# Gate products before up products, weights in 4 MB pieces, and a reordered last expert

### What is the reference?

```python
def run_block(args):
    idx_b, e = args
    xb = xpad[idx_b]
    hb = jax.nn.silu(xb @ w_gate[e]) * (xb @ w_up[e])
    return hb @ w_down[e]
...
h = h + hier_moe(...)
y_prompt = rmsnorm(h_p, g_final)[:, N_META:]
y_sample = rmsnorm(h_s, g_final)
```

### Which lines change?

Every expert now does all four quarters of the gate products, then all four of the up products. The gate strips are copied and turned after the first four steps (`turn_half(n, i, 0)`), Silu follows, and the up strips are copied and turned after the last (`turn_half(n, i, 1)`); the turned halves lie apart in the bank (`gate_up`). Each `wait_ge` count on `gu_copied` and `gu_turned` is doubled, and `weights_used` counts single pieces. The loads of the steady experts are three of 4 MB. The first expert's down products move behind the second expert's up products. In the last expert the naming and picking of the last rows (`take_rows`, `last_rows`) stand ahead of the third up piece, and the second tile's norm directly follows the first's. The prefetched pieces of the second expert are now its gate pieces 2 and 3 instead of one of gate and one of up. The removed lines of `expert` on TensorE are those of the function printed above.

```diff
...
 
         hn_rows = nc.dram_tensor("hn_rows", (TO, D), F32, kind="Internal").ap()
         def gate_up(i):
-            return ps[:, 1, 256 * (i % 2):256 * (i % 2) + 256].rearrange("p (k x t) -> p k x t", k=4, x=2)
+            return ps[:, 1, 256 * (i % 2):256 * (i % 2) + 256].rearrange("p (x k t) -> p x k t", x=2, k=4)
 
 
...
+            def expert_weights(e, base, pieces):
+
+                for j, c in pieces:
+                    name, at = ("w_gate", "w_up", "w_down")[j // 4], j % 4
+                    if base is None and j < 8:
+                        sp.dma_start(arena[:, 2048 * j:2048 * (j + 1)].rearrange("p (x n) -> p x n", x=4),
+                                     A[name][0, e].rearrange("(x b p) n -> p b x n", x=4, b=4)[:, at])\
+                            .then_inc(piece_loaded[j], 16)
                         continue
-                    sp.dma_start(arena[:, 2048 * j:2048 * (j + step)],
-                                 src[bass.ds(e, 1), :, 2048 * at:2048 * (at + step)].rearrange("e p n -> (e p) n"))\
+                    if base is not None:
+                        sp.wait_ge(weights_used, base + j + c)
+                    rows = A[name][0].rearrange("e (p k) n -> e p (k n)", p=128)
+                    sp.dma_start(arena[:, 2048 * j:2048 * (j + c)],
+                                 rows[bass.ds(e, 1), :, 2048 * at:2048 * (at + c)].rearrange("e p n -> (e p) n"))\
                         .then_inc(piece_loaded[j], 16)
 
+            WHOLE = [(0, 4), (4, 4), (8, 4)]
...
@@ -606,10 +600,9 @@
                     sp.wait_ge(mix_gla, 2 * (NCH - 1))
                     sp.wait_ge(states_stored, 32)
                 if i < 4:
-                    expert_weights(0, None, range(4 * i - 8, 4 * i - 4))
+                    expert_weights(0, None, [(j, 1) for j in range(4 * i - 8, 4 * i - 4)])
                 if i == 4:
-                    expert_weights(0, None, [8, 9])
-                    expert_weights(0, None, [10], True)
+                    expert_weights(0, None, [(8, 2), (10, 1)])
                 if i == 6:
                     sp.wait_ge(s_stored, 16)
...
-            expert_weights(1, 1, [0, 2, 4, 6, 5, 7], True)
-            sp.wait_ge(piece_loaded[1], 32)
-            sp.wait_ge(piece_loaded[3], 32)
-            expert_weights(2, 1, [1, 3], True)
-            expert_weights(2, 2, [0, 2], True)
-            expert_weights(2, 2, [4, 5, 6, 7])
+            sp.wait_ge(piece_loaded[2], 16)
+            sp.dma_start(next_second[0], A["w_gate"][0, 1].rearrange("(p k) n -> p (k n)", k=KT)[:, 4096:6144])\
+                .then_inc(piece_loaded[2], 16)
+            expert_weights(1, 0, [(0, 1), (1, 1), (4, 1), (5, 1), (6, 1), (7, 1)])
+            sp.wait_ge(piece_loaded[2], 32)
+            expert_weights(2, 0, [(2, 2)])
+            expert_weights(2, 8, [(0, 2), (4, 4)])
             sp.wait_ge(piece_loaded[8], 32)
-            sp.wait_ge(piece_loaded[10], 32)
-            expert_weights(2, 1, [8, 9, 10, 11])
+            expert_weights(2, 8, [(8, 4)])
             sp.wait_ge(small_done, 1)
             n_over = sp.value_load(novf[0:1, 0:1], min_val=0, max_val=NOP)
             with sp.Fori(3, NE - EPR) as e:
-                expert_weights(e, e, range(12))
+                expert_weights(e, 12 * e - 12, WHOLE)
             with sp.If(n_over > 0):
                 with sp.Fori(0, NOP) as o:
                     for i in range(EPR):
                         e = sp.value_load(ovexp[0:1, bass.ds(EPR * o + i, 1)], min_val=0, max_val=NE - 1)
-                        expert_weights(e, EPR * o + (NE - EPR + i), range(12))
+                        expert_weights(e, 12 * EPR * o + 12 * (NE - EPR + i - 1), WHOLE)
                 sp.nop()
             for i in range(EPR):
-                order = [0, 2, 1, 3, 4, 6, 5, 7, 8, 9, 10, 11] if i == EPR - 1 else range(12)
-                expert_weights(NE - EPR + i, EPR * n_over + (NE - EPR + i), order, i == EPR - 1)
+                pieces = [(0, 2), (2, 2)] + [(j, 1) for j in range(4, 12)] if i == EPR - 1 else WHOLE
+                expert_weights(NE - EPR + i, 12 * EPR * n_over + 12 * (NE - EPR + i - 1), pieces)
             outs = [A["y_prompt"][0, 0:128, :], A["y_prompt"][0, 128:256, :], A["y_sample"].rearrange("b t d -> (b t) d")]
             for t in range(3):
                 sp.wait_ge(fin_ready, t + 1)
...
@@ -1228,8 +1218,8 @@
                 n = EPR * m + i
                 if isinstance(n, int) and n == 0:
                     act.wait_ge(small_done, 1)
-                act.wait_ge(gu_turned, n + 1)
-                sc.activation(Hs, gate_up(i)[:, :, 0, :], ACT.Silu).then_inc(silu_ready, 1)
+                act.wait_ge(gu_turned, 2 * n + 1)
+                sc.activation(Hs, gate_up(i)[:, 0], ACT.Silu).then_inc(silu_ready, 1)
                 if last:
                     return
                 first = isinstance(m, int) and m == 0
@@ -1290,13 +1280,14 @@
             expert(m_last, 1, None)
             expert(m_last, 2, None, False, True)
             load_table(ACT.Sqrt)
-            for t in range(2):
-                token_square(t)
-                token_root(t)
-            token_square(2)
+            token_square(0)
+            token_root(0)
+            token_square(1)
             load_table(ACT.Silu)
             expert(m_last, 3, None, True)
             load_table(ACT.Sqrt)
+            token_root(1)
+            token_square(2)
             token_root(2)
             act.wait_ge(hsel_done, 1)
             sc.activation(hsel, ps[:, 6, :], ACT.Copy).then_inc(hsel_copied, 1)
...
+            dve.wait_ge(weights_used, 4)
+            ve.tensor_copy(hsel, ps[:, 0, :]).then_inc(gu_copied, 1)
             st(ve.tensor_copy(cnt, ps[:, 4, 3 * NE:4 * NE]))
             st.sync()
             st(ve.tensor_scalar(t32[0], cnt, 1.0, 1.0 / CAP, ALU.max, ALU.mult))
@@ -1902,13 +1895,17 @@
                     x_parts(inputs, xT2)
                     if sel is not None:
                         select(sel)
+                used = 12 * n - 4 if late else 12 * n
+                if not start:
+                    dve.wait_ge(weights_used, used + 4)
+                    ve.tensor_copy(GUs, ps[:, 0, :]).then_inc(gu_copied, 1)
                 if back:
                     add_part(m - 1, 0)
                     add_part(m - 1, 1)
                 if ending:
                     for x in range(4):
                         add_part(m, x)
-                dve.wait_ge(weights_used, 12 * n + 8)
+                dve.wait_ge(weights_used, used + 8)
...
                     add_part(m - 1, 2)
                     add_part(m - 1, 3)
                 dve.wait_ge(silu_ready, n + 1)
-                ve.tensor_tensor(HT, Hs, gate_up(i)[:, :, 1, :], ALU.mult)\
+                dve.wait_ge(gu_turned, 2 * n + 2)
+                ve.tensor_tensor(HT, Hs, gate_up(i)[:, 1], ALU.mult)\
                     .then_inc(hid_ready, 1)
                 if first and inputs is not None:
@@ -2032,9 +2030,13 @@
             expert(m_last, 2, None, None, slotp, True)
             n = EPR * m_last + (EPR - 1)
             for x in range(6):
+                if x == 4:
+                    dve.wait_ge(weights_used, 12 * n + 4)
+                    ve.tensor_copy(GUs, ps[:, 0, :]).then_inc(gu_copied, 1)
                 add_part(m_last, x, True)
             dve.wait_ge(gfin_ready, 4)
             last_norm(0)
+            last_norm(1)
             dve.wait_ge(rows_named, 2)
             ve.tensor_copy(wq, ps[:, 1, 1:2]).then_inc(wq_ready, 1)
             ve.tensor_scalar(rowf, ps[:, 1, 0:1], -4.0, 4.0 * NO_ROW, ALU.mult, ALU.add).then_inc(rowf_ready, 1)
@@ -2049,9 +2051,9 @@
             ve.tensor_scalar(row_s, rowc, -4.0 * SEQ, None, ALU.add).then_inc(rowf_ready, 1)
             dve.wait_ge(weights_used, 12 * n + 8)
             ve.tensor_copy(GUs, ps[:, 0, :]).then_inc(gu_copied, 1)
-            last_norm(1)
             dve.wait_ge(silu_ready, n + 1)
-            ve.tensor_tensor(HT, Hs, gate_up(EPR - 1)[:, :, 1, :], ALU.mult)\
+            dve.wait_ge(gu_turned, 2 * n + 2)
+            ve.tensor_tensor(HT, Hs, gate_up(EPR - 1)[:, 1], ALU.mult)\
                 .then_inc(hid_ready, 1)
             last_norm(2)
             dve.wait_ge(hsel_copied, 1)
...
@@ -2550,6 +2552,44 @@
                     te.matmul(ps[:, 2 + x % 2, :], ones[CAP * x:CAP * x + 1, :], gfinX[CAP * x:CAP * x + 1, :],
                               start=True, stop=True).then_inc(gains_spread, 1)
 
+            LOADED = {(0, j): 16 for j in (0, 1, 2, 3, 4, 5, 6, 7, 8, 10, 11)}
+            LOADED.update({(1, j): 16 if j == 9 else 32 for j in range(12)})
+            LOADED.update({(2, j): 48 for j in (0, 2, 4, 8)})
+            LAST_LOADED = {2: 64, 5: 48, 6: 48, 7: 48, 9: 32, 10: 48, 11: 48}
+
+            def wait_piece(n, j, last):
+
+                if isinstance(n, int) and n < 3:
+                    if (n, j) in LOADED:
+                        pe.wait_ge(piece_loaded[j], LOADED[n, j])
```

(133 more changed lines are left out.)

### Where does the old version spend its time?

How to read it: one execution, slowest core, us unless ns; L and a number is a source line. 1 busy time by engine, 2 the same in 40 slices (tenths; PEclk the granted TensorE clock), 3 DMA queues, 4 the chain that set the end, 5 groups by cost and what they waited for, 6 DMA issues and landing times.

```text
span 1530.1 us, 19858 instructions
## 1 busy us (share of the span) xinstructions
PE 1325.7 (87%) x8056; PEld 764.3 (50%) x8056; DVE 531.9 (35%) x1086; ACT 263.2 (17%) x688; POOL 87.0 (6%) x251
## 2 busy tenths in 40 slices
PE   7999999999999999899778777867877876877786
PEld 6667777765579996354333333332332342342232
DVE  5287767332564445414003103102202202202234
ACT  4452232262231112030000000000000000000003
POOL 7800000010010002000000000000000000000000
PEclk9999999999999999888888988998987988987988
DMA  9332332361359845999999999999999999999997
GB/s 222 114 111 64 102 111 60 106 171 38 130 182 360 327 155 197 398 429 427 429 425 431 426 431 426 430 427 430 427 430 426 430 427 430 429 428 427 428 424 309
DMA packets 117111, 481.00 MB, mean 314 GB/s; under 512 B 17969, under 2 KB 85877, under 8 KB 90341
## 3 DMA queue, kind: packets, MB, share of 16 engines
q1 hardware_dynamic: 115432, 475.71, 78.0%
q0 software_dynamic: 1328, 4.37, 1.0%
q10 hardware_dynamic: 288, 0.04, 0.0%
HBM read 470.03 MB, written 10.78 MB: 314 GB/s over the span
## 4 chain that ended last, share of the span: by engine, by line
PE 54%; DMA 40%; DVE 2%; issue 1%; SPq 1%; ACT 1%; POOLq 0%; POOL 0%; ACTq 0%; DVEq 0%
DMA arena<-in_w_up 40%; PE ps L2290 20%; PE ps L2595 12%; PE ps L2343 7%; PE ps L2653 2%; PE ps L2360 2%; PE ps L2428 1%; PE ps L2225 1%; PE ps L2160 1%; PE ps L2148 1%; PE ps L2627 1%; SPq L585 1%; PE ps L2504 1%; DMA arena<-in_x_prompt 1%; PE ps L2212 1%
## 5 line engine op out<-in xcount | busy, mean ns | idle before, releaser
L2595 PE MATMUL ps<-arena 128*32 128x512 f32 x2048 | 294.1, 725 | 136.1 <-DMA arena<-in_w_up 134.7
L2290 PE MATMUL ps<-arena 128*128 128x336 f32 (+1 forms) x1152 | 328.3, 442 | 0.0
L2290 PEld LDWEIGHTS ps<-arena 128*128 128x128 f32 x1152 | 215.3, 190 | 95.9 <-issue 3.7
L2595 PEld LDWEIGHTS ps<-arena 128*32 128x32 f32 x2048 | 79.8, 129 | 323.5 <-issue 321.0
L2653 PE MATMUL ps<-arena 128*32 128x512 f32 x1024 | 147.6, 727 | 19.0 <-DVE arena L1924 18.3
L1912 DVE COPY arena<-ps 128x512 f32<-128x512 f32 x31 | 21.4, 692 | 406.6 <-PE ps L2595 406.5
L2428 PE MATMUL ps<-arena 128*128 128x128 f32 (+1 forms) x672 | 125.7, 318 | 0.0
L2428 PEld LDWEIGHTS ps<-arena 128*128 128x128 f32 (+1 forms) x672 | 95.3, 196 | 47.2 <-issue 24.9
L1232 ACT ACTIVATE arena<-ps 128x128 f32<-128x128 f32 x32 | 8.9, 277 | 625.0 <-PE ps L2627 624.9
L2343 PE MATMUL ps<-arena 128*128 128x128 f32 x896 | 106.0, 278 | 0.0
L2343 PEld LDWEIGHTS ps<-arena 128*128 128x128 f32 x896 | 101.8, 192 | 5.4 <-issue 4.8
(11 more groups left out here) (433 smaller groups left out, 1055.1 us busy)
## 6 DMA issues: line engine op xcount, KB each, us to landing
arena<-in_w_down SPq DMA_DIRECT2D x59, 2048.0 KB, 23.1
arena<-in_w_gate SPq DMA_DIRECT2D x57, 2048.0 KB, 19.0
arena<-in_w_up SPq DMA_DIRECT2D x57, 2048.0 KB, 23.4
arena<-in_w_in SPq DMA_DIRECT2D x15, 2048.0 KB, 9.2
arena<-in_w_out SPq DMA_DIRECT2D x8, 2048.0 KB, 9.9
arena<-in_w_gate SPq DMA_DIRECT2D x14, 1024.0 KB, 11.6
arena<-in_w_up SPq DMA_DIRECT2D x14, 1024.0 KB, 13.3
arena<-in_w_down SPq DMA_DIRECT2D x10, 1024.0 KB, 11.9
```

The lines of the kernel that those rows point to most:

```text
L2290: mm = te.matmul(o, w, x, start=(k == 0), stop=(k == kt - 1))
L2595: mm = te.matmul(ps[CAP * x:CAP * x + CAP, 0, :], (xT0 if start else xt)[:, 4 * q + at, CAP * i:CAP * i + CAP], (next_second[up] if late a ...
```

### How long did it take before?

| what | value |
| --- | --- |
| median of 3 executions | 1528.69 us (1527.49 to 1530.44) |
| profiled execution, its own time | 1532.22 us |
| its span in the trace | 1530.1 us |
| granted TensorE clock, mean | 0.921 of full speed |
| TensorE products busy | 1325.7 us (87%) |
| VectorE busy | 531.9 us (35%) |
| ScalarE busy | 263.2 us (17%) |
| bytes moved by DMA | 481.00 MB, mean 314 GB/s |
| wait of the gate and up products (L2595) on weights | 134.7 us |
| chain that ended last | TensorE 54%, DMA 40% |

### What was expected?

The weight stream, at 428 GB/s, was taken as the limit from about 640 to 1515 us, with TensorE setting the tail's pace from 1466 us. Start +3, tail +3, less about 1: 5 us slower, 1533.5 us (1526 to 1541 in 8 of 10).

### What happened to the run time?

Run time went up by 0.81%.

The changed kernel takes 1541.40 us (median of 6 runs, 1539.03 to 1547.91), the kernel before 1529.53 us (6 runs, 1527.49 to 1531.11): 0.81% slower, ratio 1.0081, 95% interval 1.0063 to 1.0099, some 12 us. The profiled execution has a span of 1541.7 us against 1530.1 us.

What follows compares the result with a forecast made beforehand.

Steps and rivals of the forecast that it cites:

- 3 us of lost start: Second expert's start: up pieces wait for the gate products' copy and turning, issue near 618 us; 3 us of stream lost.
- 1 us for rates: Whole kernel: less about 1 us for rates and clocks, taken off the sum of start and tail.
- the 3 us at the end: Tail from 1466 us, where TensorE sets the pace: down products start near 1520 us instead of 1516.9 us.
- Picking the last rows (3.9 us) only moves: Last expert: picking filled the wait for Silu and the hidden product; now it stands ahead of the last up products.
- The second norm: Last expert: the up products' copy waits for two norms of 2.35 us on VectorE instead of one.
- The second turning: Last two experts: two half-width turnings cost about 2.1 us each, some 4 us more TensorE work, partly behind other waits.
- the way to the other side: Weight stream: fewer, longer DMA rows lift its rate by 0.7%, about 6 us, tail's clock high; end near 1524 us.

### Why was the prediction wrong?

The forecast was slower, by 5 us, to 1533.5 us (1526 to 1541 us); the median came at 1541.4 us, 0.4 us outside the range. The direction was right, the main cause was missed: of the forecast, 3 us of lost start less 1 us for rates came to nothing in sum, and the 3 us at the end were 11.6 us.

**The main cause of the loss** is ScalarE's order in the last expert: TensorE stands 4.5 us until the Silu of the gate half is done, and that wait with the slow work behind it makes 6.9 of the 11.6 us that the profiled run lost. The change makes it wait for that Silu before it names and picks the last rows, while ScalarE has the Silu behind the first tile's root, the second tile's squares and a table load (1.28 us), and the root waits for VectorE's last adds. With the Silu moved ahead of that root and those squares, and nothing else, the kernel took 1535.2 us instead of 1541.4 us. The tail, from the landing of the last but one expert's first 4 MB of weights (at 1466.40 us before and after the change) to the end, went from 75.3 to 68.4 us; the kernel before needs 63.7 us for it.

Why the wait is there at all: by the kernel's text the naming products write the bank of PSUM (TensorE's output memory) that Silu reads. The page "PSUM — Partial Sum Buffer" of the Trainium skill, section "PSUM bank collisions raise a hardware error", asks for a semaphore by bank and quadrant even where the columns differ; no run here left the wait out. For the table load, "ScalarE: Activation LUTs" of the Trainium skill, "What ACT_TABLE_LOAD costs", gives 1283 ns, which the trace's 1.28 us confirms; its further 1.38 us of draining does not show here, as the next activation starts 0.01 us behind the load (1513.24 + 1.28 us, next at 1514.53 us).

**The step that failed** is the one on the tail: "Picking the last rows (3.9 us) only moves", so the move of these products ahead of the last up products was put at nothing. I priced the moved products and VectorE's part, and forecast the down products near 1520 us, 3 us later; they came at 1526.8 us, 9.9 us later. I had not followed ScalarE's queue from the new wait on Silu back to what stands ahead of it. Before, its lateness was hidden: the picking filled that time (3.94 us from 1513.07 us, the Silu at 1514.57 us). The change took away the filler and put a wait on the late Silu in its place.

**The second norm.** I expected VectorE's two norms ahead of the copy of the up products to hold it back. In the changed kernel they do not: the copy waited 3.4 us for TensorE. With the early Silu it made no difference to the copy where the second norm stood (50.1 us behind the landing both times, 1535.9 against 1535.2 us). The step was not wrong in kind: where the gate turnings were cut as well, TensorE came earlier, and the copy behind the second norm did hold up the last turning, by 1.3 us more.

**The second turning** was named and sized about right: some 4 us of TensorE work in the last two experts, "in part behind other waits". (It is "nearly all weight loads", as the forecast says: 1.94 of 2.05 us in the trace, though the rows shown with the forecast do not have them.) With three of four blocks of the gate turning left out there, on top of the early Silu, each of the two turnings fell by 1.4 us and the work behind it came earlier by as much, so no wait covered them. The tail fell by 3.4 us, 2.8 us of it these turnings and the rest other differences between the two traces. Of the 11.6 us, then, the Silu's place makes 6.9 us and the cut blocks 2.8 us. The 1.9 us left are not assigned. The last down products alone lose 1.7 us by running at the lower clock (5.34 us for 3.64 us, with the early Silu, and with the gate turnings cut, too), but such slow stretches come and go by 1.4 to 1.7 us from trace to trace. In the kernel before it is the picking, right behind the turning, that ran slow (3.94 us, for 2.92 us with the early Silu), and the down products behind it ran at full clock. What keeps the clock low was not tested.

**The start.** The forecast of 3 us lost near 608 to 620 us was right on the cause (the up pieces of the second expert wait for the first expert's gate products to be copied and turned, and were issued at 618.4 us, forecast "near 618") and wrong on the sum: by 640 us the stream had moved as much as before (342 against 339 GB/s from 600 us), as the old order had a gap of its own from 632 to 640 us (340 GB/s, against 426 in the new one). The loss came later, 5.4 us from 640 to 720 us. The forecast took the stream alone to be the limit from 640 us on; but up to 720 us TensorE is nearly full as well (77.6 of 80 us before, with the stream at 427 GB/s, and 76.2 us after, with the stream at 398). By the kernel's text a load of 4 MB is issued only when 4 MB are used up; with loads of 2 MB again the gaps shrank (418 GB/s for 398, against 427 before).

**The rate.** "Less about 1 us for rates and clocks" was too little: with 4 MB loads the stream ran at 432 instead of 428 GB/s from 720 us on, worth 6.9 us by 1460 us, and with 2 MB loads and all else as changed it went back to 428, at the same total time (1540.3 us). This is the way to the other side that the forecast priced at 6 us: larger loads lift the rate. It came true and did not help, since the gaps ate it.

### What carries over to other kernels?

When work on one engine is put behind a result of another, follow that other engine's queue back, instruction by instruction, from the result to what it waits for: the cost of a move is set by what stands ahead there, not by the moved work. Work that looks movable may be filling a wait; look for the wait it covers before taking it away. Larger loads can raise a stream's rate and at the same time release its buffer too coarsely; look at the stretch where the consumer is behind, and at the steady one, separately.

### What was unexpected of the hardware?

In this kernel the size of a load changes the rate of a full stream by about 1%: 432 GB/s with 4 MB loads (32 KB for each partition), 428 with 2 MB loads, over the same 740 us, the DMA engines' share at 1.00 to 1.01 in both. After 4.5 us of standing still, TensorE's granted clock was at 0.50 (the 1.2 GHz level of the two, 1.2 and 2.4 GHz) from 1514 to 1518 us, and the naming of the rows took 1.52 us there; in the kernel with the early Silu it took 0.92 us. The window in the changed kernel:

```profile
1514.00:1518.00 4.00, 2.98 (x16) 2.29 (x20) 1.44 (x2) 3.96 (x7) 0.00 (x0) 0.50 0.69 283
```

The weight loads decide the cost of turning: with 64 columns and with 32 columns eight products take the same 2.05 to 2.1 us, 1.94 us of it weight loads.
